# Reordered first loads, parameter units of four pairs, own staging buffers, ScalarE evacuations and early q/k/v loads in a hybrid encoder block on 8 cores

## The chip, the cores and the metric

The kernel runs on 8 cores of one Trainium2 chip. Each core has TensorE (matrix products and transposes through PSUM), VectorE, ScalarE, GpSimd and SyncE; in the views they are PE, DVE, ACT, POOL and SP. The metric is the device time of the slowest core in microseconds (us). The eight cores don't talk to one another: core c takes batch c // 2 and one half of its sequence, the second half mirrored in time, and computes 2048 of the 4096 output rows. For the recurrences it reads all 4096 positions.

## The reference

One layer, depth 1, for x of shape (4, 4096, 1024):

```
h = rms_norm(x, norm_mix_g);  proj = h @ w_in            # 1024 -> 512 q, 128 k, 128 v, 512 u
q, k = partial_rope(q), partial_rope(k)                  # first 16 of 64 dims
attn = window_attention(q, k, v, sink)                   # 8 heads, 2 kv heads, window +-128, sink logit
ys = s5_bidirectional(u, ...)                            # 32 groups of 16, 64 complex states, 2 directions
ys = gelu(ys);  ys = ys * sigmoid(ys @ w_glu)
x = x + concat(rms_norm(attn), rms_norm(ys)) @ w_out
h = rms_norm(x, norm_ffn_g)
up = depthwise_conv(h @ w_up, width 3)                   # 2 x 2816 columns
x = x + (silu(gate) * val) @ w_down
return rms_norm(x, norm_final_g)
```

The state-space part is a diagonal complex recurrence, state = lam_bar * state + B_bar u, y = Re(C state) + D u, in both directions. lam_bar = exp(lam * step), and B_bar, powers of lam_bar and their products with B and C are computed in the kernel.

## The kernel before

Every operation is handed to a small planner (`Sched`) with a stream (an engine or a DMA queue), the buffers that it reads and writes, and an estimated cost. The planner makes a list schedule from these: an operation starts when what it depends on has ended and its engine is free, and among those that could start at the same time the one first in program order goes. Each engine's order is then fixed, and semaphores guard it. On the chip each engine works through its own list in order, so an instruction that waits holds back all that is behind it. DMAs on `dsync` are issued by SyncE, those on `dpool` by GpSimd; 12 and 8 semaphores are used in turn for them. SBUF is laid out by hand in regions; a tile that is placed over an older one waits for that one's last reader.

Stage 1, the projection. The first loads are the constants (`cpk`, 520 KB), x tiles 0 and 1, w_in rows in eight tiles of 655 KB (`wst`, seven buffers), x tiles 2 and 3 in their midst, then `prm` (49 KB: a_re, a_im, log_step), `braw` and `craw`. w_in is scaled by the norm's gain, half by ScalarE, half by VectorE (L682 to L686). 32 tiles of 128 tokens follow: `norm_pair` (square sums on ScalarE, scaling on VectorE), `proj_tile` (transposes, copied into hT by ScalarE), for the first 18 tiles `qkv_block` (a 768-column product, L744; rope on VectorE; transposes; a copy into `qkst` by VectorE, L763; stores to scratch in DRAM), and group by group of eight tiles `u_tile` (512 columns, copied into U_tm by ScalarE) and `u_out` (transposes of U_tm, copied into uL by ScalarE and VectorE in turn, L729 to L732).

Between the tiles the parameters are worked out. `params` is a chain of some 75 small VectorE instructions from prm. Then come 36 units, handed out one per tile at first and two per tile at the end (L795): `g_unit` (C times powers, six VectorE instructions on 576 or 544 elements, for two pairs of groups) and `b_unit` (B times powers, six on 512, eight transposes, a ScalarE copy into `BTst`, a store to `bt_scr`), 16 of each, and four `kd_unit` (small matmuls of B and G; the result is staged in `Bp`, the same tile that `b_unit` writes, and stored to `kd_scr`). `b_unit`, `kd_unit`, `u_out` and the transposes of `qkv_block` take PSUM banks 6 and 7 in turn, in program order.

Stage 2, the scans. When w_in and hT are no longer read, SyncE loads the B factors (`BT`, eight loads) and Toeplitz blocks (`TT`, 8 loads for each quarter q of the groups, one buffer for each quarter, so that the eight follow one another). For each of 16 pairs k: `b_mm(k)` (L873), rotation and four scans on VectorE, `y_mm(k)` (L914 to L923, reads uL, TT and the G factors). b_mm(k + 1) is ordered before the scans of pair k.

Stage 3, the gate, 17 tiles of GELU, product with w_glu, sigmoid, product and sum of squares; then the norm over all of them (rsd), transposes into mixS. kT, vaug and qT are loaded in the region 58.5 to 120 KB, over the G factors (L992 to L999); the four parts of qT have one buffer. w_out comes through two tiles in a region that the gate stage used (L1026).

Stage 4: attention and output projection, 17 blocks; exponentials wait for rsd. Stages 5 and 6: up-projection, convolution and gate; down-projection and last norm. L354, L358, L364, L370, L378 and L386 are lines of helpers (activation, tensor-tensor, tensor-scalar, scalar-tensor-tensor, matmul group, transposes), L341 that of the DMA helper and L344 that of copies.

## Time and profile before

| | us |
|---|---|
| median of 3 runs (1205.78 to 1206.42) | 1205.82 |
| the profiled execution | 1206.93 |
| its span, core 0, the slowest of 8 (1194.0 to 1205.4) | 1205.4 |
| first q/k/v matmul | 44.2 |
| first unit instruction on VectorE / last | 93.7 / 278.1 |
| first b_mm / first y_mm | 290.0 / 302.8 |
| first score matmul / w_out complete on VectorE | 459.1 / 520.8 |
| feed-forward part begins | 716 |
| TensorE, VectorE, ScalarE busy over the span | 74%, 69%, 48% |

Times in the rows are us from the span's start. In a timeline a row is the start, the length, engine, line, operation, output and inputs, count, and in brackets the idle time before it with what ended it. SPq is SyncE's issue of a DMA.

### The profile page before, as it was taken

How to read it: one execution, taken by the hardware profiler on the slowest of the kernel's cores; microseconds unless marked ns; L12 is line 12 of the kernel's file. 1: busy time of each engine (PE TensorE's matmuls, PEld its weight loads, DVE VectorE, ACT ScalarE, POOL GpSimd, SP SyncE). 2: the span in 40 equal slices, each digit the busy share in tenths (PEclk: the TensorE clock that was granted, in tenths of full speed). 3: DMA queues.
4: the chain of work that ended last, by engine and by line, in shares of the span. 5: the costliest groups of instructions: out<-in, count | busy, mean ns of one | idle time of the engine just before them, and what ended most of it. 6: DMA issues, size and time to landing. Idle time of an engine off the chain costs nothing.

```text
span 1205.4 us, 18508 instructions; the slowest of 8 cores (1194.0 to 1205.4 us)
## 1 busy us (share of the span) xinstructions
PE 897.7 (74%) x5513; PEld 487.8 (40%) x5558; DVE 829.2 (69%) x1541; ACT 574.0 (48%) x991; POOL 183.8 (15%) x218
## 2 busy tenths in 40 slices
PE   0499668624555464467787859999999999599996
PEld 0266435313333231223343325555555555244443
DVE  1479987876889686756666648889888898233322
ACT  2989433214555445534454426666666666121111
POOL 0010211011000200100000004444444443100000
PEclk9999989755667686567866779999999999799999
DMA  9463311164000394622322210532223230333331
GB/s 294 131 215 125 120 45 57 62 170 102 14 1 2 66 204 115 122 96 76 118 88 70 92 49 9 74 43 36 36 36 36 36 36 1 70 114 114 120 107 71
DMA packets 53939, 101.70 MB, mean 84 GB/s; under 512 B 4832, under 2 KB 31968, under 8 KB 53712
## 3 DMA queue, kind: packets, MB, share of 16 engines
q1 hardware_dynamic: 24336, 74.40, 19.4%
q0 software_dynamic: 29504, 26.11, 13.4%
q8 instruction: 46, 0.75, 0.3%
q14 instruction: 53, 0.43, 0.1%
HBM read 92.74 MB, written 25.58 MB: 98 GB/s over the span
## 4 chain that ended last, share of the span: by engine, by line
PE 57%; DVE 15%; issue 10%; DMA 9%; ACT 7%; SPq 1%; DVEq 0%; POOL 0%; ACTq 0%; POOLq 0%
PE ps L378 48%; DVE sb L358 9%; ACT sb L354 7%; DMA sb<-q_scr 3%; PE ps L744 3%; PE ps L386 3%; PE ps L923 2%; DMA sb<-prm 2%; DMA sb<-w_out 1%; DVE sb L370 1%; DVE sb L1046 1%; DVE sb L894 1%; DMA kd_scr<-sb 1%; DVE sb L364 1%; PE ps L914 1%
## 5 line engine op out<-in xcount | busy, mean ns | idle before, releaser
L378 PE MATMUL ps<-sb,sb 128*128 128x412 bf16 (+4 forms) x3521 | 687.4, 354 | 69.0 <-ACT sb L354 39.1
L378 PEld LDWEIGHTS ps<-sb,sb 128*128 128x128 bf16 (+1 forms) x3560 | 341.8, 105 | 392.0 <-issue 135.9
L354 ACT ACTIVATE sb<-ps 128x512 bf16<-128x512 f32 (+6 forms) x303 | 212.9, 736 | 258.2 <-PE ps L378 89.7
L370 DVE SCALAR_TENSOR_TENSOR sb<-ps,sb,sb 128x410 f32<-128x410 f32 (+1 forms) x440 | 273.5, 642 | 41.8 <-ACT sb L354 21.4
L354 ACT ACTIVATE sb<-sb 128x410 f32<-128x410 f32 (+9 forms) x319 | 170.1, 539 | 207.7 <-DVE sb L358 171.7
L358 DVE TENSOR_TENSOR sb<-sb,sb 128x512 f32<-128x512 f32 (+9 forms) x347 | 212.3, 636 | 39.0 <-ACT sb L354 21.5
L358 DVE TENSOR_TENSOR sb<-ps,sb 128x512 f32<-128x512 f32 (+5 forms) x210 | 108.6, 518 | 150.9 <-PE ps L378 130.9
L386 PE MATMUL ps<-sb,sb 128*128 128x128 bf16 x942 | 91.7, 251 | 151.7 <-DVE sb L344 44.6
L354 ACT ACTIVATE sb<-ps,sb 128x410 f32<-128x410 f32 (+1 forms) x220 | 152.1, 692 | 107.4 <-PE ps L378 104.6
L358 POOL TENSOR_TENSOR sb<-sb,sb 128x410 bf16<-128x410 f32 (+1 forms) x110 | 116.2, 1056 | 363.6 <-PE ps L378 215.7
L386 PEld LDWEIGHTS ps<-sb,sb 128*128 128x128 bf16 x942 | 70.6, 112 | 182.1 <-issue 176.1
L744 PE MATMUL ps<-sb,sb 128*128 128x256 bf16 (+1 forms) x282 | 56.5, 360 | 14.3 <-DVE sb L358 13.4
L364 DVE TENSOR_SCALAR sb<-sb,sb 128x1024 bf16<-128x1024 f32 (+2 forms) x78 | 50.2, 657 | 24.4 <-DMA sb<-w_out 10.6
L354 ACT ACTIVATE sb<-sb,sb 128x1 f32<-128x1 f32 (+5 forms) x87 | 40.2, 462 | 43.1 <-DVE sb L1046 32.7
L344 DVE COPY sb<-ps 128x512 bf16<-128x512 bf16 (+3 forms) x52 | 44.4, 861 | 19.6 <-PE ps L386 17.7
L914 PE MATMUL ps<-sb,sb 128*128 128x272 bf16 x64 | 14.5, 368 | 53.3 <-DVE sb L358 53.3
L370 DVE SCALAR_TENSOR_TENSOR sb<-sb,sb,sb 128x1024 bf16<-128x1024 f32 (+1 forms) x33 | 42.4, 1283 | 12.1 <-ACT sb L354 9.0
L744 PEld LDWEIGHTS ps<-sb,sb 128*128 128x128 bf16 x288 | 29.6, 105 | 40.1 <-issue 24.3
L894 DVE TENSOR_TENSOR_SCAN sb<-sb,sb 128x128 bf16<-128x128 f32 (+1 forms) x64 | 35.7, 559 | 6.6
L341 POOL DMA_DIRECT2D sb<-w_up x22 | 19.9, 907 | 123.3 <-ACT sb L354 108.7
L1046 DVE SCALAR_TENSOR_TENSOR sb<-sb 128x512 bf16<-128x512 f32 (+1 forms) x34 | 32.5, 955 | 2.0
L923 PE MATMUL ps<-sb,sb 64*128 64x272 bf16 x256 | 31.6, 424 | 0.0
(47 smaller groups left out, 226.8 us busy)
## 6 DMA issues: line engine op xcount, KB each, us to landing
sb<-x SPq DMA_DIRECT2D x49, 512.0 KB, 4.4
sb<-w_up POOLq DMA_DIRECT2D x22, 512.0 KB, 9.1
x_scr<-sb SPq DMA_DIRECT2D x17, 512.0 KB, 2.9
sb<-x_scr SPq DMA_DIRECT2D x16, 512.0 KB, 3.7
y<-sb SPq DMA_DIRECT2D x16, 512.0 KB, 2.7
...
```

What stands on the lines that cost most here:

```text
L344: S.op(st, lambda e: e.tensor_copy(out=out, in_=in_), reads, writes, cost=(C_DVE_F + fsz(out) / C_DVE_E) * (4 if st == "pool" else 1))
L354: return e.activation(out=out, in_=in_, func=func, scale=scale, **kw)
L358: S.op(st, lambda e: e.tensor_tensor(out=out, in0=in0, in1=in1, op=op), reads, writes, cost=(C_DVE_F + fsz(out) / C_DVE_E) * (4 if st == " ...
L364: S.op(st, lambda e: e.tensor_scalar(out=out, in0=in0, scalar1=s1, scalar2=None, op0=op0), reads, writes, cost=c_)
L370: S.op("dve", lambda e: e.scalar_tensor_tensor(out=out, in0=in0, scalar=scalar, in1=in1, op0=op0, op1=op1), reads, writes, cost=C_DVE_F + ...
L378: ins = e.matmul(out, l, r, start=(i == 0), stop=(i == n - 1))
L386: ins = e.transpose(o, i_, ident)
L744: ins = e.matmul(psq[:, lo:hi], lt[kc], w_in[:, kc, lo:hi], start=(kc == 0), stop=(kc == 7))
L894: S.op("dve", lambda e, rho=rho, w_=w_, z_=z_: e.tensor_tensor_scan(out=z_, data0=rho, data1=w_, initial=0.0, op0=ALU.mult, op1=ALU.add), ...
L914: ins = e.matmul(out, uL[:, g, s, 0:128], TT[:, g, 128 - 128 * s:400 - 128 * s], start=(s == 0), stop=False, skip_group_check=True)
L923: ins = e.matmul(out, zt[i][rows, r_, c0:c0 + 128], Gt[d][rows, gq, k, m0:m0 + 17, :].rearrange("p m c -> p (m c)"), start=False, stop=(s ...
L1046: return lambda e: e.scalar_tensor_tensor(out=jk_, in0=src, scalar=1.0, in1=src, op0=ALU.mult, op1=ALU.mult, accum_out=sc[:, 0:1])
```

## The change

- First loads: the constants are packed anew, so that ident, gcol, posc, sink and ifr come first (170 of the 1015 columns); these are loaded first, then x0, x1, prm, all eight w_in tiles (an eighth buffer; they now lie partly over uL), x2, x3, craw, braw, and last the other constants with a buffer of their own (`b_cpl`).
- Units of four pairs: 8 g_units, 8 b_units, 4 kd_units, six VectorE instructions of 1152, 1088 or 1024 elements each; a b_unit makes two rounds of transposes, copy into BTst and store. They are handed out from tile 2 to tile 28 by one formula.
- Own staging buffers: kd_unit writes `kdst`; U_tm's two buffers become one; vst moves.
- The copies into qkst and all four of u_out go to ScalarE.
- BT becomes four tiles, one for each quarter; qT, kT and vaug lie over them (94.5 to 121 KB), qT with four buffers, and their loads stand behind the scans in program order, ahead of the gate stage. The up and down weights' region starts at 121 KB instead of 120.

```diff
-_CPL = (("ident", 128), ("msk", 256), ("cw", 132), ("cb", 44), ("dsk", 4), ("gcol", 8), ("gout", 8), ("posc", 18),
-        ("sink", 8), ("ifr", 8), ("m16", 16), ("m7", 1), ("sidx", 384))
+_CPL = (("ident", 128), ("gcol", 8), ("posc", 18), ("sink", 8), ("ifr", 8), ("cw", 132), ("cb", 44), ("dsk", 4),
+        ("gout", 8), ("msk", 256), ("m16", 16), ("m7", 1), ("sidx", 384))
...
+    early = CP_OFF["cw"][0]
...
+    wst, b_wst = pair_of(region(26.5, 66.5), [128, 1280], F32, "wst", 8)
...
-    U_tm = [AR.alloc([128, 32, 8, 16], BF16, b_ut[i]) for i in range(2)]
+    U_tm = [AR.alloc([128, 32, 8, 16], BF16, b_ut[0])] * 2
+    b_ut[1] = b_ut[0]
...
-    dma("dsync", cpk[:], cpk_d[:, :], writes=[b_cp])
+    dma("dsync", cpk[:, 0:early], cpk_d[:, 0:early], writes=[b_cp])
     load_x(0)
     load_x(1)
-    def load_w(kc):
-        dma("dsync", wst[kc % 7][:], win_d[kc * 128:(kc + 1) * 128, :], writes=[b_wst[kc % 7]])
-
-    for kc in range(7):
-        load_w(kc)
-        if kc == 3:
-            load_x(2)
-            load_x(3)
     dma("dsync", prm[:, 0:3, :].rearrange("p a b -> p (a b)"), prm_d[:, :], writes=[b_prm])
+    for kc in range(8):
+        dma("dsync", wst[kc][:], win_d[kc * 128:(kc + 1) * 128, :], writes=[b_wst[kc]])
+    load_x(2)
+    load_x(3)
+    dma("dsync", craw[:], ck_d[:, :, :], writes=[b_craw])
     dma("dsync", braw[:], bpk_d[:, :, :], writes=[b_braw])
-    dma("dsync", craw[:], ck_d[:, :, :], writes=[b_craw])
+    dma("dsync", cpk[:, early:CPK], cpk_d[:, early:CPK], writes=[b_cpl])
     tcopy("dve", ident[:], cst("ident"), [b_cp], [b_ident])
-    tcopy("dve", msk[:], cst("msk"), [b_cp], [b_msk])
+    tcopy("dve", msk[:], cst("msk"), [b_cpl], [b_msk])
...
-        i = nextb("m", [6, 7])
-        pb = bankb(i)
-        transposes([(pb[:, ((k * 2 + ri) * 2 + h) * 128:((k * 2 + ri) * 2 + h + 1) * 128],
-                     Bp[:, ri, k * 256 + h * 128:k * 256 + h * 128 + 128])
-                    for k in range(2) for ri in range(2) for h in range(2)], ident[:], [b_Bp, b_ident], [BK[i]])
-        acopy(BTst[:], pb, [BK[i]], [b_BTst])
-        dma("dpool", bt_d[:, dk0:dk0 + 2, :].rearrange("p a b -> p (a b)"), BTst[:], reads=[b_BTst], writes=[b_btd[d][c]])
+        for kk in range(0, 4, 2):
+            i = nextb("m", [6, 7])
+            pb = bankb(i)
+            transposes([(pb[:, ((k * 2 + ri) * 2 + h) * 128:((k * 2 + ri) * 2 + h + 1) * 128],
+                         Bp[:, ri, (kk + k) * 256 + h * 128:(kk + k) * 256 + h * 128 + 128])
+                        for k in range(2) for ri in range(2) for h in range(2)], ident[:], [b_Bp, b_ident], [BK[i]])
+            acopy(BTst[:], pb, [BK[i]], [b_BTst])
+            dma("dpool", bt_d[:, dk0 + kk:dk0 + kk + 2, :].rearrange("p a b -> p (a b)"), BTst[:], reads=[b_BTst],
+                writes=[b_btd[d][c]])
...
-        kdst = Bp[:].rearrange("p a b -> p (a b)")
-        acopy(kdst[:, 0:512], ps, [BK[i]], [b_Bp])
...
+        acopy(kdst[:, 0:512], ps, [BK[i]], [b_kdst])
...
-            if q % 2 == 0:
-                acopy(o_, i_, [BK[i]], [b_uL[q][g]])
-            else:
-                tcopy("dve", o_, i_, [BK[i]], [b_uL[q][g]])
+            acopy(o_, i_, [BK[i]], [b_uL[q][g]])
...
-        tcopy("dve", qkst[:, :, b4 * 128:b4 * 128 + 128], pb[:, 0:640].rearrange("p (c t) -> p c t", c=5), [BK[i]],
+        acopy(qkst[:, :, b4 * 128:b4 * 128 + 128], pb[:, 0:640].rearrange("p (c t) -> p c t", c=5), [BK[i]],
               [b_qkst])
...
-    for q in range(4):
-        for c in (2 * q, 2 * q + 1):
-            units += [(g_unit, (0, c)), (g_unit, (1, c)), (b_unit, (0, c)), (b_unit, (1, c))]
-        units.append((kd_unit, (q,)))
+    for c in range(4):
+        units += [(g_unit, (0, c)), (g_unit, (1, c)), (b_unit, (0, c)), (kd_unit, (c,)), (b_unit, (1, c))]
...
-            ndo = (len(units) * 1) // (32 - t) if t < 31 else len(units)
-            for _ in range(ndo):
+            if t >= 2 and units and (t - 2) * 20 >= (20 - len(units)) * 27:
                 fn, a = units.pop(0)
                 fn(*a)
...
-    BT = AR.alloc([128, 32, 2, 2, 128], BF16, [b for r in b_BT for b in r])
+    BT = [AR.alloc([128, 2, 4, 2, 2, 128], BF16, b_BT[q]) for q in range(4)]
...
+    AR = region(94.5, 121)
+    b_qT = [Buf(f"qT{c}") for c in range(4)]
+    qT = AR.alloc([128, 4, T_EXT], BF16, b_qT)
+    kT, b_kT = one(AR, [128, T_KV], BF16, "kT")
+    vaug, b_v = one(AR, [128, 18, 2, 65], BF16, "vaug")
+    dma("dsync", kT[:], ks_d[:, :], reads=b_ksd, writes=[b_kT])
+    dma("dsync", vaug[:].rearrange("p t g d -> p t (g d)"), vs_d[:, :, :], reads=b_vsd, writes=[b_v])
+    for c in range(4):
+        dma("dsync", qT[:, c, :], qs_d[:, c, 0:T_EXT], reads=b_qsd, writes=[b_qT[c]])
...
-    AR_W = region(120, 173.5)
+    AR = region(58.5, 94.5)
+    AR_W = region(121, 173.5)
```

## Rows read from the trace of the kernel before

**Rows 1.** Busy times by stretch, core 0: stretch, length, each engine, clock, DMA.
```profile
44.18:93.70 49.52, 43.22 (x311) 28.88 (x318) 34.39 (x120) 43.86 (x82) 4.97 (x8) 0.97 0.62 188
...
93.70:278.10 184.40, 115.28 (x866) 76.52 (x877) 156.56 (x276) 75.64 (x120) 24.18 (x43) 0.82 0.33 97
...
278.10:290.00 11.90, 8.54 (x88) 6.91 (x88) 4.52 (x7) 5.26 (x8) 2.76 (x5) 0.50 0.72 174
...
302.80:416.00 113.20, 63.99 (x560) 36.41 (x560) 97.09 (x148) 57.60 (x111) 1.43 (x2) 0.68 0.05 8
```

**Rows 2.** Timeline of the start, all engines.
```profile
11.74 1.36 ACT L354 ACTIVATE sb<-sb,sb 128x1280 bf16<-128x1280 f32 x1 [3.74 <-DMA sb<-w_in]
...
14.08 0.89 DVE L364 TENSOR_SCALAR sb<-sb,sb 128x1280 bf16<-128x1280 f32 x1 [7.34 <-DMA sb<-w_in]
...
26.89 1.20 ACT L354 ACTIVATE sb<-sb 128x32 f32<-128x32 f32 x2 [13.79 <-DMA sb<-prm]
...
44.18 3.88 PE L744 MATMUL ps<-sb,sb 128*128 128x512 bf16 x16 [0.59 <-DVE sb L364]
```

**Rows 3.** VectorE's groups by shape, 93.7 to 278.1 us: busy, mean ns, idle before.
```profile
L358 DVE TENSOR_TENSOR sb<-sb,sb 128x512 f32<-128x512 f32 x64 | 41.7, 687 | 2.1
...
L358 DVE TENSOR_TENSOR sb<-sb,sb 128x576 f32<-128x576 f32 x30 | 21.6, 754 | 1.1
...
L344 DVE COPY sb<-ps 128x640 bf16<-128x640 bf16 x13 | 6.3, 486 | 7.5 <-PE ps L386 7.5
L344 DVE COPY sb<-ps 128x1024 bf16<-128x1024 bf16 x5 | 6.1, 1218 | 0.0
```

**Rows 4.** VectorE's waits, 93.7 to 278.1 us: total, times, longest.
```profile
DVE sb L344 <- PE ps L386: 7.5, 3, 3.9
DVE sb L358 <- DMA kd_scr<-sb: 5.4, 2, 2.7
```

**Rows 5.** ScalarE's groups by shape, 0 to 302 us.
```profile
L354 ACT ACTIVATE sb<-ps 128x1024 bf16<-128x1024 bf16 x56 | 56.9, 1022 | 44.4 <-PE ps L386 36.0 <-DMA bt_scr<-sb 8.5
...
L354 ACT ACTIVATE sb<-ps 128x640 bf16<-128x640 f32 x18 | 12.7, 703 | 38.2 <-PE ps L744 36.8 <-PE ps L386 1.4
```

**Rows 6.** Timeline: last u tiles on TensorE, copies on ScalarE, first b_mm.
```profile
222.66 3.62 PE L378 MATMUL ps<-sb,sb 128*128 128x512 bf16 x8 [1.25 <-ACT sb L354]
...
230.23 0.60 ACT L354 ACTIVATE sb<-ps 128x512 bf16<-128x512 f32 x1 [1.13 <-PE ps L378]
231.96 0.60 ACT L354 ACTIVATE sb<-ps 128x512 bf16<-128x512 f32 x1 [1.13 <-PE ps L378]
...
290.04 2.56 PE L873 MATMUL ps<-sb,sb 128*64 128x128 bf16 x32
```

**Rows 7.** SyncE's issues after stage 1, merged.
```profile
252.66 24.30 SPq L341 DMA_DIRECT2D sb<-kd_scr  x21
```

**Rows 8.** DMA issues by tile: count, KB each, median us to landing.
```profile
sb<-bt_scr SPq DMA_DIRECT2D x8, 512.0 KB, 5.3
...
sb<-kd_scr SPq DMA_DIRECT2D x32, 100.0 KB, 2.8
sb<-q_scr SPq DMA_DIRECT2D x4, 544.0 KB, 10.5
```

**Rows 9.** ScalarE's wait for the stores, and the stores' landing times.
```profile
ACT sb L354 <- DMA bt_scr<-sb: 8.5, 2, 4.5
...
DMA to landing us min/median/max: 2.3/3.4/7.0
```

**Rows 10.** Timeline between scans and attention.
```profile
416.70 12.91 SPq L341 DMA_DIRECT2D sb<-q_scr  x2
...
459.05 4.70 PE L378 MATMUL ps<-sb,sb 64*128 64x512 bf16 x11 [7.16 <-DMA sb<-q_scr]
```

**Rows 11.** The same timeline later: w_down and w_out.
```profile
495.17 1.59 POOL L341 DMA_DIRECT2D sb<-w_down  x3
...
520.06 0.75 DVE L364 TENSOR_SCALAR sb<-sb,sb 128x1024 bf16<-128x1024 f32 x1 [2.24 <-DMA sb<-w_out]
```

More of the change, by code:

```diff
@@ L399, in build_program @@
     AR = region(0, 8.25)
-    cpk, b_cp = one(AR, [128, CPK], F32, "cpk")
+    b_cp, b_cpl = Buf("cpk"), Buf("cpl")
+    cpk = AR.alloc([128, CPK], F32, [b_cp, b_cpl])
     ident, b_ident = one(AR, [128, 128], BF16, "ident")
@@ L593, in g_unit @@
                 Gt.append(AR_G.alloc([128, 2, 16, NM[dd], 16], BF16, b_G[dd]))
-        k0, nm = 2 * c, NM[d]
+        k0, nm = 4 * c, NM[d]
         dk0 = 16 * d + k0
-        shp = [128, 2, nm, 16]
-        cr = [v3(craw[:, ri, :])[:, dk0:dk0 + 2, :].unsqueeze(2).to_broadcast(shp) for ri in range(2)]
+        shp = [128, 4, nm, 16]
+        cr = [v3(craw[:, ri, :])[:, dk0:dk0 + 4, :].unsqueeze(2).to_broadcast(shp) for ri in range(2)]
         pw = []
         for ri in range(2):
-            p_ = PW[:, 0:nm, ri, dk0:dk0 + 2]
+            p_ = PW[:, 0:nm, ri, dk0:dk0 + 4]
             if d == 1:
@@ L603, in g_unit @@
             pw.append(p_.rearrange("p m k -> p k m").unsqueeze(3).to_broadcast(shp))
-        n_ = 2 * nm * 16
-        u_, v_ = (t_[:, 0:n_].rearrange("p (k m c) -> p k m c", k=2, m=nm) for t_ in (t1, t2))
+        n_ = 4 * nm * 16
+        u_, v_ = (t_[:, 0:n_].rearrange("p (k m c) -> p k m c", k=4, m=nm) for t_ in (t1, t2))
         RG = [b_craw, b_PW]
@@ L627, in b_unit @@
             pw.append(p_.rearrange("p m k -> p k m").unsqueeze(3).to_broadcast(shp))
-        u_, v_ = (t_[:, 0:512].rearrange("p (k m c) -> p k m c", k=2, m=16) for t_ in (t1, t2))
+        u_, v_ = (t_[:, 0:1024].rearrange("p (k m c) -> p k m c", k=4, m=16) for t_ in (t1, t2))
         RG = [b_bbar, b_PW]
-        o_ = [Bp[:, ri, :].rearrange("p (k m c) -> p k m c", k=2, m=16) for ri in range(2)]
+        o_ = [Bp[:, ri, :].rearrange("p (k m c) -> p k m c", k=4, m=16) for ri in range(2)]
         tt("dve", u_, bb[0], pw[0], ALU.mult, RG, [b_t1])
@@ L669, in f @@
             return ins
-        S.op("pe", f, [b_BD] + [b_G[d][c] for d in range(2) for c in (2 * q, 2 * q + 1)], [BK[i], BK[i0]], cost=2.5)
-        kdst = Bp[:].rearrange("p a b -> p (a b)")
-        acopy(kdst[:, 0:512], ps, [BK[i]], [b_Bp])
-        tt("dve", kdst[:, 240:256], ps[:, 240:256], diagD[:, q, :], ALU.add, [BK[i], b_diagD, b_Bp], [b_Bp])
-        tt("dve", kdst[:, 512:528], ps0[:, 0:16], diagD[:, q, :], ALU.add, [BK[i0], b_diagD], [b_Bp])
-        dma("dpool", kd_d[128 * q:128 * q + 128, :], kdst[:, 0:528], reads=[b_Bp], writes=[b_kdd[q]])
+        S.op("pe", f, [b_BD] + [b_G[d][q] for d in range(2)], [BK[i], BK[i0]], cost=2.5)
+        acopy(kdst[:, 0:512], ps, [BK[i]], [b_kdst])
+        tt("dve", kdst[:, 240:256], ps[:, 240:256], diagD[:, q, :], ALU.add, [BK[i], b_diagD, b_kdst], [b_kdst])
+        tt("dve", kdst[:, 512:528], ps0[:, 0:16], diagD[:, q, :], ALU.add, [BK[i0], b_diagD], [b_kdst])
+        dma("dpool", kd_d[128 * q:128 * q + 128, :], kdst[:, 0:528], reads=[b_kdst], writes=[b_kdd[q]])
     for kc in range(8):
-        i4 = kc % 7
-        if kc == 7:
-            load_w(7)
+        i4 = kc
         if kc % 2 == 0:
@@ L686, in build_program @@
                writes=[b_win])
+    uL = AR_U.alloc([128, 32, 2, 256], BF16, [b for r in b_uL for b in r])
     b_qsd = [Buf(f"qsd{i}") for i in range(5)]
@@ L794, in build_program @@
                     u_out(t // 8 - 1)
-            ndo = (len(units) * 1) // (32 - t) if t < 31 else len(units)
-            for _ in range(ndo):
+            if t >= 2 and units and (t - 2) * 20 >= (20 - len(units)) * 27:
                 fn, a = units.pop(0)
                 fn(*a)
+    assert not units
     for j in range(8):
@@ L824, in build_program @@
             reads=[b_kdd[q]], writes=[b_T2])
[L825 removed]
+    acopy(UE[96:128, :, 31], uL[96:128, :, 0, 128], [r[2] for r in b_uL] + [b_cpl], [b_UE], scale=m7[96:128, 0:1])
     AR = region(154.5, 207.8)
@@ L991, in build_program @@
     dma("dsync", gains[:], gains_d.partition_broadcast(128), writes=[b_gains])
-    AR = region(58.5, 120)
-    qT, b_qT = one(AR, [128, 4, T_EXT], BF16, "qT")
-    kT, b_kT = one(AR, [128, T_KV], BF16, "kT")
-    vaug, b_v = one(AR, [128, 18, 2, 65], BF16, "vaug")
-    dma("dsync", kT[:], ks_d[:, :], reads=b_ksd, writes=[b_kT])
-    dma("dsync", vaug[:].rearrange("p t g d -> p t (g d)"), vs_d[:, :, :], reads=b_vsd, writes=[b_v])
-    for c in range(4):
-        dma("dsync", qT[:, c, :], qs_d[:, c, 0:T_EXT], reads=b_qsd, writes=[b_qT])
-    AR_W = region(120, 173.5)
+    AR = region(58.5, 94.5)
+    AR_W = region(121, 173.5)
     NW = 4
```

57 lines of the change are left out of this document (27 added, 30 removed).

## Prediction

> **What bounds the kernel now.** I read the profile in this order: the busy times by stretch, the timeline of the start, VectorE's instruction groups and waits in the parameter stretch, the timeline where the scans begin, and the timeline between the scans and attention. The reader should see that no single engine sets the end. Three stretches do, one after the other, and the change touches all three.
>
> At the start ScalarE stands before the first exponential of the step sizes until prm lands at 26.9 us, and the first q/k/v matmul runs at 44.2 us [rows 2]. From the first parameter unit (93.7 us) to the last one (278.1 us) VectorE is busy 156.6 of 184.4 us, ScalarE only 75.6, TensorE 115.3 [rows 1]: VectorE is the bound, and the first scan matmul (290.0 us, [rows 6]) comes 12 us after its last unit. The scans (303 to 416 us) are VectorE's too, 97.1 of 113.2 us [rows 1], and their arithmetic isn't changed. Behind them TensorE stands 7.2 us before a score matmul that waits for q; the last gate matmul stands behind it in TensorE's queue, and the norm over all gate tiles behind that [rows 10]. The feed-forward part, from about 716 us on, is untouched; I expect it to move as a block.
>
> **Part 1, the first loads.** Two w_in tiles were taken up at 11.74 and 14.08 us, so 655 KB take about 2.34 us [rows 2]. After the change there stand ahead of the first weight 87 KB of constants instead of 520 KB, and prm's 49 KB: 0.38 MB less, 1.4 us. The eighth weight should land at 10.3 + 7 x 2.34 = 26.7 us, with 0.9 us of scaling at 28. That is the lower bound of the first q/k/v matmul. Above it: x2 and x3 now follow the weights (1.05 MB, 3.7 us at the same rate), and the mask cast on VectorE waits for the second half of the constants, which comes after the C and B parameters as well (another 1.5 MB, 5 us): 36 us if those stand in front. I take 31 us (nearer the lower end, since a square and a cast block only what is queued behind them). Before, 49.5 us lay between this matmul and the first unit. Some 4.5 us of the small parameter instructions now run while weights arrive, so the first unit is due at 31 + 45 = 76 us (bounds 70 and 85) instead of 93.7.
>
> **Part 2, units of four pairs.** A 512-element unit instruction takes 687 ns, a 576-element one 754 ns [rows 3]: 1.05 ns per element and 0.151 us fixed. The 32 G and B units had 6 each, 192; now it is 96 of twice the size, which saves 96 x 0.151 = 14.5 us. No row shows an f32 instruction of 1024 or 1152 elements; between nothing and twice 0.151 each, I take the line through the two rows.
>
> **Part 3, evacuations to ScalarE.** In the unit stretch VectorE loses 13 copies of 640 (0.486 each, 6.3 us) and 5 of 1024 (1.218, 6.1 us) [rows 3]. ScalarE pays 0.703 and 1.022 for such shapes [rows 5], 14.3 us there. It is busy 75.6 of 184.4 us in that stretch, so this is covered; ahead of it (44.2 to 93.7 us) it is busy 43.9 of 49.5 [rows 1], where five more copies are 3.5 us and the cover is almost gone; part 1's upper bound holds that. In VectorE's queue the waits of these copies for TensorE go, 7.5 us [rows 4].
>
> **Part 4, own staging buffers.** Kd no longer borrows the B unit's tile, so VectorE's wait for the kd store goes, 5.4 us [rows 4]. But BTst stays one buffer and each B unit now fills it twice in a row: ScalarE's second copy waits for the first store. That is 8 new waits of about a store's landing, median 3.4 us [rows 9]. They cost nothing where other ScalarE work is queued between the halves, 27 us where none is; with ScalarE less than half busy I take none on the path, and keep the rest for a rival.
>
> VectorE's stretch is then 156.6 - 14.5 - 6.3 - 6.1 = 129.7 us of work. Of 27.8 us idle, 7.5 and 5.4 go, and I let 2.6 more go with kd's tail; 12.3 stay (bounds 5 and 28). Together 142 us: the last unit ends at 76 + 142 = 218 us instead of 278.
>
> **Part 5, the end of the stage.** It gets longer. U_tm is now one buffer: the last group's u tiles can be copied only after the transposes of group 2, and those take their PSUM banks in turn behind the last B unit. Before, the last u tiles ran from 222.7 us on, beside the units [rows 6]. After: two halves of the last unit (transposes 1.0, copy 1.0, store 3.4, copy 1.0: 6.4 us), 3 us for group 2's last transposes and copies, six u tiles (the first took 3.62 us, the copies of the others come 1.73 us apart [rows 6]: 12.3 us), a load of B factors, 5.3 us [rows 8]: 27 us, less some 3 where copies run beside transposes: 24 us (bounds 12 as before, 32). The trace shows that TensorE's clock fell to 0.50 in the last 12 us before the scans [rows 1], the lower level of 1.2 GHz, while it mostly transposed, and that matmuls brought it back within one u tile [rows 6]. The Trainium skill ("TensorE: Matmul & The Clock Gate", Part 4: PE-mode transpose) says that transposes don't count as activity for the clock; by that rule this tail starts at the lower level, and if it stayed there the sum would be 9 us worse. So b_mm(0) is due at 242 us instead of 290.
>
> The Toeplitz loads add to that. Each quarter's eight loads wait for one another, 2.8 us to landing [rows 8]; 21 of them took 24.3 us [rows 7] while before nothing waited. Now all quarters are ready when w_in is released, so the first quarter may be complete only some 28 us after the last u tile, where the first readout matmul wants it 19 us after; two pairs of scans can run ahead meanwhile. I take 4 us (bounds 0 and 10). Effective start of the scans 246: -44 us.
>
> **Part 6, q, k and v over spent B factors.** The loads no longer wait for the last readout matmul, and the q parts no longer for one another (four loads, 10.5 us each [rows 8]). They run in the scans, where the DMA engines are 5% busy [rows 1]. TensorE's 7.2 us before the scores goes [rows 10]; what is late next is the gate tiles' own round, 1.9 us each, so the whole is gained or nearly (bounds -4 and -9). w_out's loads wait for the same tiles and move along. One w_down tile now lies over Y and joins the burst that is loaded beside w_out [rows 11]: +1 us (0 to 4).
>
> **Sum.** -44 - 7.2 + 1 = -50 us. The profiled execution took 1206.9 us, 1.5 us more than its span and 1.1 more than the median; 1206.9 - 50 = 1157, as a median 1156 us. With every bound good it is 1124, with every bound bad 1201. A difference under 0.2%, 2.4 us, I call none.
>
> **The rivals.**
> - *The end stays short* (0.20). TensorE and ScalarE have over a third of the unit stretch to spare [rows 1], so all u tiles may be done beside the units, as before. For it: before, that was so. Against: the bank order above. Tail 12, no wait for Toeplitz loads, four us less idle: 20 us better, 1136; at the best bounds 1124.
> - *ScalarE's second copies cost their wait* (0.14). For it: the same wait stands in the trace twice, 8.5 us [rows 9]. Eight at 3.4 plus the issue: about 32 us worse, 1188. Against: in-between work.
> - *The start is not won* (0.09): VectorE's mask cast and ScalarE's squares take prm's place as the wait. Then 14 of the 18 us of part 1 are lost: 1170.
> - *The tail runs at the lower clock* (0.04): 1165. Against: the clock came back within one u tile [rows 6].
> - *Slower* (0.03): the single BTst buffer blocks ScalarE's queue, and the hT and q copies behind it, at the longest landing, 7.0 us [rows 9]: 8 x 7.6 with the issue, 61 us, gives 1217. It decides from 6.3 us a wait on, where the 50 us are spent; the median stands against it. Between this and the second rival lies no change (0.02).
>
> **Numbers.** The forecast has 0.48, its own range 1142 to 1170. The range 1124 to 1186 leaves out the slower cases (0.05), half of the second rival and a little of the good side. Faster 0.95, same 0.02, slower 0.03.
>
> **What would show it.** ScalarE's wait for prm should be gone and the first q/k/v matmul stand near 31 us; 96 unit instructions of 1.2 to 1.36 us; VectorE's last unit near 218 us and the first b_mm some 24 us later, with u tiles between; no wait for q behind the scans; from the feed-forward part on the same lengths as before. Wrong would be: ScalarE waits for bt_scr that add to over 10 us, TensorE waiting for kd_scr loads in the first scans beyond 10 us, or units ending after 240 us.

## The result, and the profile after

The changed kernel takes 1212.11 us (median of 5 runs) against 1205.82; the ratio is 1.0044 with a 95% interval of 1.0025 to 1.0063. It is 0.4% slower, where 1156 us and a gain were forecast. Ratios leave executions out in which one die ran at a lower clock, so below they count before medians. The profiled execution took 1208.93 us, its span is 1207.4 us, and the rows are those of core 6.

How the milestones moved in the profiled executions (us; before is core 0, after core 6):

| | before | forecast | after |
|---|---|---|---|
| first q/k/v matmul | 44.2 | 31 | 40.7 |
| first unit instruction | 93.7 | 76 | 86.4 |
| last unit instruction ends | 278.1 | 218 | 238.2 |
| first b_mm | 290.0 | 242 | 277.4 |
| first y_mm | 302.8 | not given | 325.7 |
| last y_mm ends, mean of 8 cores | 414.4 | about 370 | 421.9 |

(The last forecast is the prediction's -44 us for the scans.)

Busy times by stretch after, which answer to [rows 1] (length, PE, PEld, DVE, ACT, POOL, granted clock, DMA share, GB/s):

```profile
0.00:40.68 40.68, 2.02 (x17) 1.58 (x17) 10.34 (x43) 16.43 (x27) 2.30 (x7) 1.00 0.74 234
40.68:86.40 45.72, 39.14 (x289) 25.71 (x289) 31.10 (x103) 38.55 (x71) 5.17 (x8) 0.96 0.62 191
86.40:238.20 151.80, 108.64 (x811) 69.12 (x811) 135.66 (x170) 83.91 (x135) 24.30 (x41) 0.83 0.27 85
238.20:277.40 39.20, 26.56 (x195) 16.87 (x194) 2.03 (x6) 26.61 (x41) 3.29 (x7) 0.85 0.29 72
277.40:325.70 48.30, 8.75 (x97) 6.57 (x98) 20.64 (x30) 7.23 (x14) 0.00 (x0) 0.50 0.55 128
```

The unit stretch shrank from 184.4 to 151.8 us, and VectorE still fills it. What was gained went into the next two rows: 39 us in which VectorE does 2 us of work, and 48 us in which no engine is busy half the time. Before, the same two steps, from the last unit to the first y_mm, took 25 us; now they take 87.

The tail and the first scans on TensorE, after (start, duration, shape and count, idle time before and who ended it; u tiles are L379 with 512 columns):

```profile
239.83 1.89 PE L379 MATMUL ps<-sb,sb 128*128 128x512 bf16 x8
...
245.08 1.06 PE L387 MATMUL ps<-sb,sb 128*128 128x128 bf16 x16
...
256.41 4.03 PE L379 MATMUL ps<-sb,sb 128*128 128x512 bf16 x9 [1.75 <-ACT sb L355]
259.39 10.38 PE L379 MATMUL ps<-sb,sb 128*128 128x512 bf16 x41
270.60 1.05 PE L387 MATMUL ps<-sb,sb 128*128 128x128 bf16 x16 [0.84 <-ACT sb L355]
...
277.38 2.77 PE L867 MATMUL ps<-sb,sb 128*64 128x128 bf16 x32 [2.57 <-DMA sb<-bt_scr]
...
325.67 1.06 PE L908 MATMUL ps<-sb,sb 128*128 128x272 bf16 x4 [24.16 <-DMA sb<-kd_scr]
```

Transposes (L387), those of the last B unit and of u group 2, run from 245 to 254.7 us, behind the last unit's end at 238.2. At that end TensorE still had u tiles and the last kd_unit to do, so that the unit's transposes began 6.9 us later. The last u tiles come behind the transposes, from 256.4 to 269.8 us; in the old kernel they were over before the last unit. SyncE issues its first B factor load at 269.90. TensorE then stands 24.16 us before the first y_mm, which waits for a load from kd_scr. The chain that ended last runs through 14 such loads, one after another, from 271 to 325.5 us; two of them:

```profile
299.35 3.48 DMA sb<-kd_scr
...
302.89 3.44 DMA sb<-kd_scr
```

### The profile page after: what moved, and what is told of

Same layout as the page of the kernel before. It is cut to its first block, busy times and chain, and to the rows that moved or that the text cites. A ratio compares the mean times of both kernels' runs of the same rounds, so it can differ in the third digit from the quotient of the medians.

```text
span 1207.4 us, 18369 instructions; the slowest of 8 cores (1195.4 to 1207.4 us)
## 1 busy us (share of the span) xinstructions
PE 906.8 (75%) x5558; PEld 487.0 (40%) x5558; DVE 802.0 (66%) x1419; ACT 585.3 (48%) x1012; POOL 184.9 (15%) x218
## 4 chain that ended last, share of the span: by engine, by line
PE 59%; DVE 12%; DMA 10%; issue 10%; ACT 8%; SPq 0%; DVEq 0%; ACTq 0%; POOL 0%; POOLq 0%
PE ps L379 50%; ACT sb L355 8%; DVE sb L359 7%; DMA sb<-kd_scr 4%; PE ps L740 3%; PE ps L387 3%; PE ps L917 2%; DMA sb<-cpk 2%; DVE sb L1043 1%; DMA sb<-w_out 1%; DVE sb L371 1%; DVE sb L365 1%; PE ps L908 1%; DMA sb<-w_down 1%; DMA sb<-prm 1%
## 5 line engine op out<-in xcount | busy, mean ns | idle before, releaser
L379 PE MATMUL ps<-sb,sb 128*128 128x412 bf16 (+4 forms) x3560 | 695.7, 356 | 60.5 <-ACT sb L355 41.4
L379 PEld LDWEIGHTS ps<-sb,sb 128*128 128x128 bf16 (+1 forms) x3560 | 343.4, 105 | 391.9 <-issue 135.6
L355 ACT ACTIVATE sb<-ps 128x512 bf16<-128x512 f32 (+7 forms) x329 | 230.8, 742 | 250.8 <-PE ps L379 86.4
L371 DVE SCALAR_TENSOR_TENSOR sb<-ps,sb,sb 128x410 f32<-128x410 f32 (+1 forms) x440 | 274.7, 642 | 40.7 <-ACT sb L355 19.9
L355 ACT ACTIVATE sb<-sb 128x410 f32<-128x410 f32 (+7 forms) x319 | 169.4, 538 | 207.3 <-DVE sb L359 177.2
L359 DVE TENSOR_TENSOR sb<-sb,sb 128x512 bf16<-128x512 bf16 (+10 forms) x259 | 200.9, 799 | 80.6 <-ACT sb L355 41.7
L387 PE MATMUL ps<-sb,sb 128*128 128x128 bf16 x942 | 88.1, 245 | 125.3 <-DVE sb L365 77.2
L387 PEld LDWEIGHTS ps<-sb,sb 128*128 128x128 bf16 x942 | 68.1, 109 | 154.6 <-issue 147.4
L740 PE MATMUL ps<-sb,sb 128*128 128x256 bf16 (+1 forms) x288 | 64.3, 388 | 19.1 <-DVE sb L359 16.5
L908 PE MATMUL ps<-sb,sb 128*128 128x272 bf16 x64 | 14.9, 377 | 66.5 <-DVE sb L359 40.7
L740 PEld LDWEIGHTS ps<-sb,sb 128*128 128x128 bf16 x288 | 31.0, 112 | 50.0 <-issue 37.8
L371 DVE SCALAR_TENSOR_TENSOR sb<-sb,sb,sb 128x1024 bf16<-128x1024 f32 (+1 forms) x33 | 42.3, 1283 | 11.4 <-ACT sb L355 8.9
L908 PEld LDWEIGHTS ps<-sb,sb 128*128 128x128 bf16 x64 | 6.3, 116 | 74.1 <-issue 72.3
L867 PE MATMUL ps<-sb,sb 128*64 128x128 bf16 (+1 forms) x256 | 21.8, 346 | 18.0 <-DVE sb L359 15.4
## 6 DMA issues: line engine op xcount, KB each, us to landing
sb<-w_in SPq DMA_DIRECT2D x8, 640.0 KB, 13.5
```

The source lines that it names most:

```text
L355: return e.activation(out=out, in_=in_, func=func, scale=scale, **kw)
L359: S.op(st, lambda e: e.tensor_tensor(out=out, in0=in0, in1=in1, op=op), reads, writes, cost=(C_DVE_F + fsz(out) / C_DVE_E) * (4 if st == " ...
L371: S.op("dve", lambda e: e.scalar_tensor_tensor(out=out, in0=in0, scalar=scalar, in1=in1, op0=op0, op1=op1), reads, writes, cost=C_DVE_F + ...
L379: ins = e.matmul(out, l, r, start=(i == 0), stop=(i == n - 1))
L387: ins = e.transpose(o, i_, ident)
L740: ins = e.matmul(psq[:, lo:hi], lt[kc], w_in[:, kc, lo:hi], start=(kc == 0), stop=(kc == 7))
```

## The experiments

Each is told with its median, its ratio to the kernel before with the 95% interval, and where the scans end: the mean over the 8 cores of the profiled execution of the end of the last y_mm, 414.4 us before and 421.9 after. Rows of an experiment are those of its slowest core. No experiment changes what is computed. u_banks, on which several build, differs from the new kernel in one line.

### Toeplitz loads: one buffer, or a chain of eight?

t2_split:

```diff
-    T2, b_T2 = one(AR, [128, 32, 16], BF16, "T2")
+    b_T2 = [Buf(f"T2{q}") for q in range(4)]
+    T2 = AR.alloc([128, 32, 16], BF16, b_T2)
```

with b_T2[q] at the load and in y_mm's reads. t_split also replaces `b_T[q]` by eight buffers, one per load.

> The changed kernel with one buffer of dependences per quarter for T2, the small part of the Toeplitz factors (it was one for all four quarters); its memory is the same. Theory S (the first readout matmul waits for the T2 load of the last quarter, because T2 is one buffer, and so for nearly all 36 loads): the first y_mm moves from 325.7 us to about 300 us, TensorE's wait before it from 24.2 us to under 3, and the time from 1212 to about 1188 us. Rival C (the eight loads of one quarter, each of which waits for the one before, set the time by themselves): the first y_mm moves by less than 5 us, the time stays at 1208 to 1212. Third (VectorE's scans, of which two pairs ran ahead, set the end anyway): the wait before the first y_mm goes but the last y_mm moves by less than 10 us; 1202 to 1210.

> The changed kernel with one buffer per quarter for T2 and one for each of the eight Toeplitz loads of a quarter, so that no load waits for another on account of its buffer. Theory S (T2's single buffer is the cause): the same as with T2 alone divided, or up to 6 us better, 1182 to 1188. Rival C (the chain of eight loads is the cause): about 1188 here although T2 alone gave nothing. Third (the loads are bound by their transfer or by their queue, not by the order that buffers set): first y_mm within 5 us of 325.7, 1207 to 1212.

t2_split: 1198.29 us, 0.9901 (0.9874 to 0.9927), scans end at 408.5. t_split: 1190.86 us, 0.9827 (0.9801 to 0.9854), 402.7. TensorE's rows, of t2_split and then of t_split:

```profile
306.32 1.06 PE L909 MATMUL ps<-sb,sb 128*128 128x272 bf16 x4 [19.70 <-DMA sb<-kd_scr]
```

```profile
289.95 1.07 PE L909 MATMUL ps<-sb,sb 128*128 128x272 bf16 x4 [2.35 <-DMA sb<-kd_scr]
```

Both are causes: by the ratios, dividing T2 is worth 17 us, and undoing the chain as well 9 more. (The chain alone, with T2 left whole, was not run.) With T2 divided, the first y_mm no longer waits for the last quarter, but TensorE still stands 19.7 us, now for its own quarter's chain of eight; with the chain gone too, 2.35 us are left. SyncE shows why. Of the new kernel:

```profile
278.12 4.66 SPq L342 DMA_DIRECT2D sb<-kd_scr  x2
...
285.12 22.41 SPq L342 DMA_DIRECT2D sb<-kd_scr  x20
```

Of t_split:

```profile
270.97 4.57 SPq L342 DMA_DIRECT2D sb<-kd_scr  x8
...
279.30 4.21 SPq L342 DMA_DIRECT2D sb<-kd_scr  x8
```

Eight loads are issued in 4.6 us where two had taken as long. Each then takes longer to land (a median of 7.8 us, 3.5 in the new kernel), but eight are under way at once: the transfers weren't the limit, the order that one buffer sets was. Theory S named one of two causes, and rival C the other; neither time that they gave for t2_split, 1188 and 1208 to 1212, came.

### What put the u tiles behind the last unit?

u_banks is the new kernel with this in `u_out`:

```diff
-            i = nextb("m", [6, 7])
+            i = 4 + q % 2
```

before_u1 is the kernel before with one U_tm, before_banks the kernel before with the line above, before_u1_banks has both:

```diff
-    U_tm = [AR.alloc([128, 32, 8, 16], BF16, b_ut[i]) for i in range(2)]
+    U_tm = [AR.alloc([128, 32, 8, 16], BF16, b_ut[0])] * 2
+    b_ut[1] = b_ut[0]
```

> The changed kernel with the transposes of finished u tiles in PSUM banks 4 and 5, as used by the q/k/v matmuls, instead of in turn with the unit's transposes in banks 6 and 7. Theory B (the turn order of the banks puts the transposes of u groups 1 and 2 behind the last unit, and the single U_tm then puts the last u tiles behind them): the last u tile moves from 269.8 us to about 240 to 245, the first b_mm from 277.4 to about 250, and the time falls by 20 to 30 us, to 1182 to 1192. Rival (the single U_tm alone, or VectorE's copies, set the last u tile): less than 6 us, 1206 to 1212. Against both stands that the loads of the Toeplitz factors begin when the u tiles end, so that what is won before the first b_mm shows at the first y_mm in full.

> The kernel before with one change of the new kernel alone: U_tm, the tile that gathers a group of u before its transposes, has one buffer instead of two. Theory U (the single U_tm is what put the last u tiles behind the last unit, since they wait for the transposes of the group before): the last u tile moves from 235.8 us to behind the last unit at 278 us, the Toeplitz loads begin that much later, and the time rises by 15 to 40 us, to 1220 to 1245. Rival B (the unit order and the banks of the new kernel did it, and one U_tm would do in the old order): last u tile before 250 us, 1206 to 1210.

> The kernel before, two U_tm buffers kept, with the transposes of finished u groups in PSUM banks 4 and 5. Theory P (the turn of the banks costs only where one U_tm makes the next group's u tiles wait for those transposes): 1203 to 1208, as the kernel before. Rival Q (the turn costs by itself, in the kernel before too): below 1195.

> The kernel before_u1 (one U_tm) with the transposes of finished u groups in banks 4 and 5. Theory P (both are needed for the loss): back from 1241 to 1204 to 1212. Rival Q (one U_tm costs by itself, and the banks' gain in the new kernel came from elsewhere): 1230 to 1242.

| | two U_tm | one U_tm |
|---|---|---|
| old units, banks in turn | 1 (the kernel before), scans end 414.4 | 1.0289 (1.0266 to 1.0312), 453.5 |
| old units, banks 4 and 5 | 1.0029 (1.0005 to 1.0054), 418.8 | 0.9980 (0.9963 to 0.9998), 411.9 |
| new kernel, banks in turn | not run | 1.0044, 421.9 |
| new kernel, banks 4 and 5 | not run | 0.9627 (0.9606 to 0.9648), 374.4 |

The medians are 1241.42 us (before_u1), 1209.81 (before_banks), 1204.48 (before_u1_banks) and 1165.67 (u_banks). In the old kernel other banks by themselves gain nothing, and one U_tm with other banks costs nothing. One U_tm with the banks in turn costs 35 us. That pair is in the new kernel, and undoing its half, the banks, gives back 50 us there by the ratios (46 by the medians), twice the 20 to 30 that Theory B expected. u_banks on TensorE:

```profile
202.23 1.95 PE L379 MATMUL ps<-sb,sb 128*128 128x512 bf16 x8
205.29 1.05 PE L387 MATMUL ps<-sb,sb 128*128 128x128 bf16 x16 [1.11 <-DVE sb L359]
...
213.22 2.77 PE L867 MATMUL ps<-sb,sb 128*64 128x128 bf16 x32 [3.18 <-DMA sb<-bt_scr]
...
234.91 2.73 PE L661 MATMUL ps<-sb,sb 128*32 128x240 bf16 x40 [6.16 <-ACT sb L355]
...
259.93 1.49 PE L867 MATMUL ps<-sb,sb 128*64 128x128 bf16 x16 [19.30 <-DVE sb L359]
266.18 1.07 PE L908 MATMUL ps<-sb,sb 128*128 128x272 bf16 x4 [4.76 <-DVE sb L359]
```

The last u tile ends at 204 us, 30 us before the last unit (234.4); in the old kernel too it came before the last unit. The first b_mm runs at 213, and what ends last before the first y_mm is VectorE, not a load from kd_scr: most Toeplitz loads, T2's single buffer and all, run beside the units again. So most of the wait of the section above came from the late u tiles, and the two sections' gains don't simply add. It is hidden and not gone: in bt2 (below), where VectorE begins earlier, TensorE stands 11.11 us for kd_scr again.

### The start: the mask cast, or the loads ahead of it?

mask_late moves the mask cast on VectorE behind the units; start is u_banks with another load order:

```diff
     for kc in range(8):
         dma("dsync", wst[kc][:], win_d[kc * 128:(kc + 1) * 128, :], writes=[b_wst[kc]])
-    load_x(2)
-    load_x(3)
+        if kc == 3:
+            dma("dsync", cpk[:, early:CPK], cpk_d[:, early:CPK], writes=[b_cpl])
+            load_x(2)
+            load_x(3)
     dma("dsync", craw[:], ck_d[:, :, :], writes=[b_craw])
     dma("dsync", braw[:], bpk_d[:, :, :], writes=[b_braw])
-    dma("dsync", cpk[:, early:CPK], cpk_d[:, early:CPK], writes=[b_cpl])
```

> The changed kernel with the cast of the masks on VectorE moved from the start to behind the last unit (it waited 16.7 us for the second part of the constants). Theory M (this wait is what holds the start): first q/k/v matmul from 40.7 to about 34 us, first unit from 86.4 to about 79, the time down by 6 to 8 us, 1204 to 1206. Rival X (x2 and x3, now loaded behind the weights, hold ScalarE's squares until 28 us, and the q/k/v matmul comes when the eighth weight is scaled, whatever VectorE did): first matmul at 38 to 41 us, 1210 to 1212. Third: the start is won but the units end no earlier, since TensorE's q/k/v blocks set their pace: 1209 to 1212.

> The kernel u_banks with x2, x3 and the second part of the constants loaded behind the fourth weight instead of behind the eighth. Theory D (what stood ahead of VectorE's constants and ScalarE's square in the load queue was the start's wait, now that prm comes early): first q/k/v matmul from 40.6 us to 32 to 35, first unit from 86.9 to about 80, time from 1165.7 to 1158 to 1161. Rival W (the DMA engines were busy all the time from 10 to 30 us, so that the eighth weight only comes later by what is put ahead of it): first matmul at 37 to 41 us, 1163 to 1167. Third: the start is won but x4 and the following tiles, loaded in turn into four buffers, hold the blocks: 1162 to 1166.

mask_late: 1213.02 us, 1.0023 (1.0004 to 1.0041), scans end 422.9; nothing won. start: 1156.66 us, 0.9590 (0.9574 to 0.9607), 368.1 against u_banks' 374.4. In the new kernel, which answers to [rows 2]:

```profile
9.50 1.28 ACT L355 ACT_TABLE_LOAD   x1 [9.50 <-DMA sb<-prm]
...
29.12 1.06 ACT L355 ACTIVATE sb<-sb 128x1024 bf16<-128x1024 f32 x1 [12.18 <-DMA sb<-x]
...
30.39 1.35 ACT L355 ACTIVATE sb<-sb,sb 128x1280 bf16<-128x1280 f32 x1
...
33.57 0.29 DVE L345 CAST sb<-sb 128x256 bf16<-128x256 f32 x1 [16.69 <-DMA sb<-cpk]
...
34.64 0.89 DVE L365 TENSOR_SCALAR sb<-sb,sb 128x1280 bf16<-128x1280 f32 x1
...
40.68 4.24 PE L740 MATMUL ps<-sb,sb 128*128 128x512 bf16 x16 [0.78 <-DVE sb L359]
```

The instructions of 1280 columns scale weights. One stands behind ScalarE's square of x2, one behind VectorE's mask cast. The chain that ended last runs through the load of the second constants, so VectorE's wait was the later one:

```profile
12.46 21.02 DMA sb<-cpk
```

Five scalings were still to come at 33.6 us. They take turns on the two engines, each behind the one before, since all eight write one dependence buffer (`b_win`); that takes until 40.4 us and is read from the rows, not tested by a run.

In mask_late the next reader of the same constants, the scaling of diagD, stands there instead:

```profile
33.39 0.23 DVE L365 TENSOR_SCALAR sb<-sb 128x16 f32<-128x16 f32 x1 [17.11 <-DMA sb<-cpk]
```

In start:

```profile
18.78 0.29 DVE L345 CAST sb<-sb 128x256 bf16<-128x256 f32 x1 [7.33 <-DMA sb<-cpk]
...
32.84 4.18 PE L741 MATMUL ps<-sb,sb 128*128 128x512 bf16 x16 [0.78 <-DVE sb L359]
```

The wait for prm is gone in all three. What replaced it is not one instruction but the order of the loads: put the second constants, x2 and x3 ahead of the last four weights, and the first q/k/v matmul comes 7 us earlier on the mean of the cores (40.4 us in u_banks, 33.6), although the last weights then come later. Theory D held. Theory M wasn't put to the test, since the wait that mask_late was to remove stayed with another reader; and start moves the constants and x2 together, so no run separates the two.

### Units and evacuations, each by itself

halves is u_banks with each unit instruction cut in two (two pairs of groups each, the same elements); evac_dve is u_banks with the copies into qkst and every second copy of u_out back on VectorE, as in the old kernel.

> The kernel u_banks with each unit instruction cut into two of two pairs each: the same elements, 192 instructions instead of 96, all else as it was. The prediction's step 2 (0.151 us fixed in each instruction, and VectorE sets the unit stretch): VectorE's busy time in the stretch rises from 137.0 us by 14.5, the last unit instruction ends some 14 us later than 234.4, and the time rises from 1165.7 to 1176 to 1180. Rival (the stretch is set by the q/k/v blocks and the u tiles, not by VectorE's units): busy time up by 14.5, time up by less than 5. Second rival (the fixed part is smaller in back-to-back instructions): busy time up by less than 8.

> The kernel u_banks with the copies of the turned q and k and of every second group of u back on VectorE, as in the kernel before. The prediction's step 3 (12.4 us off VectorE in the unit stretch, covered on ScalarE, and 7.5 us of waits for TensorE in VectorE's queue): the last unit some 12 to 20 us later, time from 1165.7 to 1176 to 1186. Rival (ScalarE, which paces the blocks by its squares and copies, gains what VectorE loses): 1163 to 1170.

halves: 1177.62 us, 0.9759 (0.9738 to 0.9780), scans end 389.1, 14.7 later than u_banks. evac_dve: 1177.95 us, 0.9752 (0.9728 to 0.9775), 387.6, 13.2 later. VectorE's groups of u_banks and of halves (count | busy, mean ns | idle):

```profile
L359 DVE TENSOR_TENSOR sb<-sb,sb 128x1024 f32<-128x1024 f32 x32 | 38.0, 1221 | 0.8
...
L359 DVE TENSOR_TENSOR sb<-sb,sb 128x1152 f32<-128x1152 f32 x14 | 18.6, 1355 | 0.3
```

```profile
L359 DVE TENSOR_TENSOR sb<-sb,sb 128x512 f32<-128x512 f32 x66 | 42.9, 687 | 2.2
L359 DVE TENSOR_TENSOR sb<-sb,sb 128x576 f32<-128x576 f32 x32 | 23.1, 752 | 0.8
```

Two instructions of 687 ns do what one of 1221 does: 153 ns each saved, 14.7 us over 96, and in halves the scans end that much later. VectorE's copies in evac_dve, from 86 to 260 us:

```profile
L345 DVE COPY sb<-ps 128x1024 bf16<-128x1024 bf16 x8 | 9.7, 1215 | 0.0
L345 DVE COPY sb<-ps 128x640 bf16<-128x640 bf16 x13 | 6.3, 483 | 0.0
```

They are 16.0 us of work, and no wait for TensorE stands before them, where the kernel before had 7.5 us [rows 3]; the scans end 13.2 us later. So the work of both terms of the prediction was real and on the path. The waits that part 3 also counted don't show here, where u_out uses other banks.

### The staging of B factors

bt2 is u_banks with two BTst, one for each half of a unit. stage_y is bt2 with BTst and kdst where Y will lie, instead of under the sine tables.

```diff
-    BTst, b_BTst = one(AR, [128, 1024], BF16, "BTst")
+    BTst, b_BTst = pair_of(AR, [128, 1024], BF16, "BTst", 2)
...
-            acopy(BTst[:], pb, [BK[i]], [b_BTst])
+            acopy(BTst[kk // 2][:], pb, [BK[i]], [b_BTst[kk // 2]])
```

> The kernel u_banks with a second BTst, so that the two halves of a B unit are staged in two buffers. In u_banks ScalarE stood before the copies of the last B units until a store of 2.5 to 10 us had landed, and the first sine tables came behind them (VectorE stood 17 us before the first scan's products). Theory A (the waits for bt_scr set the start of the scans there): first y_mm from 266.2 us to 252 to 257, time from 1165.7 to 1152 to 1157. Rival T (the tables, the pool queue or the stores themselves come just as late, or the Toeplitz loads, with their single T2, are late next): first y_mm at 262 to 267, 1161 to 1167.

> The kernel bt2 with the staging tiles BTst and kdst placed where the readout tile Y will lie instead of where the sine tables will lie. In bt2 ScalarE's first sine table stood 4.1 us until the last store of B factors had landed. Theory O (the tables' memory lay over the staging tiles): this wait goes, VectorE's first scan products come some 4 us earlier than 246.8 us. As the first y_mm waited 11.1 us for kd_scr in bt2, the time moves little: 1155 to 1159, from 1159.2. Rival (the tables come behind the copies in ScalarE's queue anyway): first products at 245 to 248 us.

bt2: 1159.17 us, 0.9606 (0.9588 to 0.9624), scans end 370.4. stage_y: 1156.51 us, 0.9584 (0.9564 to 0.9604), 368.1. ScalarE's rows of u_banks:

```profile
217.41 1.02 ACT L355 ACTIVATE sb<-ps 128x1024 bf16<-128x1024 bf16 x1 [6.24 <-DMA bt_scr<-sb]
...
233.74 1.02 ACT L355 ACTIVATE sb<-ps 128x1024 bf16<-128x1024 bf16 x1 [4.72 <-DMA bt_scr<-sb]
...
245.63 1.02 ACT L355 ACTIVATE sb<-ps 128x1024 bf16<-128x1024 bf16 x1 [5.65 <-DMA bt_scr<-sb]
249.82 1.02 ACT L355 ACTIVATE sb<-ps 128x1024 bf16<-128x1024 bf16 x1 [3.16 <-DMA bt_scr<-sb]
253.76 1.28 ACT L355 ACT_TABLE_LOAD   x1 [2.92 <-DMA bt_scr<-sb]
```

Of stage_y:

```profile
231.51 1.28 ACT L355 ACT_TABLE_LOAD   x1
```

In u_banks the first sine table comes 19 us after the last unit, behind two copies that wait for stores and then for the last store itself, because the table's memory lies over the staging tile. In stage_y it comes 2.4 us after it, and the first scan products at 239.12 us (246.76 in bt2). Theory O holds for the tables. bt2 by itself gained 4 us of scan time, 6.5 of the medians and 2.5 by the ratios, where 9 to 14 were expected: TensorE then stood 11.1 us before y_mm for kd_scr, 12.9 in stage_y. The row of bt2:

```profile
261.53 1.06 PE L908 MATMUL ps<-sb,sb 128*128 128x272 bf16 x4 [11.11 <-DMA sb<-kd_scr]
```

The intervals of bt2's and u_banks' ratios overlap, so the size of its gain is uncertain.

### q, k and v alone

before_qkv is the kernel before with the q/k/v loads moved behind the scans' loop, into 94.5 to 121 KB, as in the new kernel.

> The kernel before with the last part of the change alone: q, k and v are loaded over the spent B factors while the scans run, q in four parts with a buffer each. The prediction's step 6: TensorE's 7.2 us before the scores goes, the time falls by 4 to 9 us, to 1197 to 1202. Rival (the w_out and w_down loads or the norm are late next): 1204 to 1207.

1205.57 us, 0.9996 (0.9985 to 1.0006): no gain. TensorE of the kernel before, on core 5 and on core 2, beside core 0's 7.16 us in [rows 10]:

```profile
450.56 1.66 PE L378 MATMUL ps<-sb,sb 64*128 64x512 bf16 x6 [0.72 <-DMA sb<-q_scr]
```

```profile
456.92 3.48 PE L378 MATMUL ps<-sb,sb 64*128 64x512 bf16 x7 [8.09 <-DMA sb<-q_scr]
```

Across the cores the wait is 0.72 to 8.09 us, 5.5 on average. From the last y_mm to the first score it took 42.3 us on average before and 36.8 with the early loads: there the whole 5.5 us are won. But w_out is complete on VectorE, which waits for its loads, only 2.9 us earlier (102.0 us behind the last y_mm, then 99.1), and the feed-forward part begins 2.6 us earlier (298.5, then 295.9), of which the time shows nothing outside its interval. So half of the wait was cover for what comes next, and the rival held.

### All mends together

best has u_banks' banks, start's load order, stage_y's staging and t_split's buffers.

> All mends together: u groups in banks 4 and 5, two BTst buffers that lie under Y, the second constants and x2, x3 behind the fourth weight, T2 in a buffer per quarter and the Toeplitz factors in one per load. If they add: start 9 us, second BTst 6.5, tables 4, and up to 7 of the wait for kd_scr that bt2 showed: from 1165.7 to 1138 to 1146, against 1206 before. Rival (they remove the same wait twice): 1150 to 1157.

1146.83 us, 0.9502 (0.9485 to 0.9518), scans end at 358.5: 5% faster than the kernel before and 5.4% than the changed one. It lies between the two expectations, 1 us above the sum's range; which mend gives how much of it isn't separated.

## Why the prediction was wrong, point by point

- **What bounds the kernel**, three stretches one after the other: right, but a fourth, from the last unit to the first y_mm, was 25 us long before and became the costliest.
- **Part 1, first loads**: failed. prm's wait went (ScalarE starts at 9.5 us), but the first matmul came at 40.7 us, beyond the bound of 36. The loads came as forecast: the eighth weight was issued at 7.9 us and took 18.7 to land, 26.6 where 26.7 was forecast. The rival "the start is not won" is most of what happened, with the mask cast and x2's square as it said: the first unit came 10 us later than forecast, of the 18 to be won. The step that failed is the choice of 31 in place of 36, because a square and a cast block only what is queued behind them: weight scalings were queued behind both, and five of them still had to run one after another once the second constants had landed at 33.5 us, which the bound of 36 left out. With the loads in another order 32.8 us is reached, so 31 was nearly possible, but not in this order.
- **Part 2, units**: right; 14.5 us forecast, 14.7 measured by halves.
- **Part 3, evacuations**: the work was right in size; 12.4 us forecast, 16.0 on VectorE and 13.2 in the scans' end by evac_dve. The 7.5 us of waits were taken off as well, and no run shows that they came off. The unit stretch was 151.8 us, not 142: VectorE was busy 135.7 us in it, not 129.7, and idled 16.1, not 12.3 (6.9 of it before a B unit's last step, for TensorE's transposes, where it had been 3.4). The records of neighbouring instructions overlap a little: before, the groups of this stretch add to 168.5 us where busy time was 156.6, after, they add to 144.6 where it was 135.7. So durations taken out don't come off busy time in full. Two more norm scalings of 0.75 us also fell into the stretch.
- **Part 4, own staging**: the wait for the kd store is gone. ScalarE's waits for bt_scr came to 3.3 us in all, so the second rival and the slower one, both on BTst, were wrong for this kernel. Where u_banks uncovers them they are 22.7 us (6.24 + 4.72 + 5.65 + 3.16 + 2.92).
- **Part 5, the end of the stage**: failed, and this turned the sign. It named both mechanisms, one U_tm and loads that follow one another, and mis-sized both. The tail was 39.2 us, not 24, beyond the bound of 32. The last u tiles took 13.4 us (12.3 forecast), the B factor load 7.5 to the first b_mm (5.3); but from the last unit to those u tiles passed 18.2 us (256.4 - 238.2), not 6.4 + 3, of which 6.9 passed before the unit's transposes began, behind u tiles and the last kd_unit in TensorE's queue; and the 3 us of overlap weren't there. The Toeplitz loads were given 4 us, at most 10, by counting only the first quarter's chain, 28 us from the last u tile; TensorE waited 24.2. What was missed is that y_mm also reads T2, one buffer for four quarters, and with it waits for the last one: 55.9 us (269.8 to 325.67). The first quarter's chain was mis-sized too: in t2_split, where it alone is left, it took 36.5 us (269.8 to 306.32). From first b_mm to first y_mm passed 48.3 us; two pairs of scans that ran ahead meanwhile gave some of it back (the scans end 7.5 us later, the first y_mm 20 on the mean of the cores, 301.9 to 322.3). The lower clock of the tail, a rival, came only for a short stretch (rows below this list).
- **Part 6, q, k, v**: failed in size. The wait went, as forecast, but -7.2 us was one core's wait taken for the time of all; before_qkv shows 5.5 us at the first score on the mean of the cores, 2.6 up to the feed-forward part and none in the time. The w_down tile's +1 doesn't show: from the first feed-forward matmul to the end the cores took 486.6 us before and 485.9 after on average.
- **The sum**: -44 for the start of the scans became +7.5 at their end. Of these 51 us the start is 10, the unit stretch 10 (busy time and idle time, part 3), the tail 15, and the Toeplitz loads the rest, some 16 (the first three by the rows of core 6, the sum by the mean of the cores). What the units and the evacuations were to save in work came. With the banks undone (u_banks) it is -40 (374.4), and the time 1165.7, inside the range given; that is no proof of the sum, for there the tail that was priced at 24 us isn't there, and the late start and the waits for BTst stand in its place. "Slower" was among the rivals (0.03), for ScalarE's waits on BTst; it came for another reason.

One thing is worked out, not shown: that group 2's transposes fell behind the last unit because the planner, with one U_tm and banks 6 and 7 shared with the units' transposes, ordered them so. The square of four runs shows that both are needed, and the rows show the order; the planner's own reasons weren't traced.

On the tail's clock, these are the stretches of the new kernel (length, busy times, granted clock, DMA share, GB/s):

```profile
250.00:256.40 6.40, 1.78 (x16) 1.33 (x17) 0.00 (x0) 4.13 (x6) 0.54 (x1) 0.65 0.11 41
256.40:260.00 3.60, 3.59 (x9) 1.50 (x10) 0.00 (x0) 3.12 (x5) 0.00 (x0) 0.50 0.00 0
260.00:270.00 10.00, 9.77 (x41) 5.57 (x38) 0.56 (x1) 7.33 (x15) 0.00 (x0) 0.89 0.00 0
```

The clock fell while TensorE did nothing but some transposes, was at its lower level (0.50, 1.2 GHz) for the first of the last u tiles, and came back during the others, as the prediction argued against this rival. Nine matmuls took 3.6 us there where eight had taken 1.89 at 239.83, an estimated loss of 1.5 us and not 9. That the clock fell fits what the Trainium skill ("TensorE: Matmul & The Clock Gate", Part 4: PE-mode transpose) says, that transposes don't count as TensorE being busy in the same way; but TensorE also stood idle for most of the stretch before, so this isn't a test of it.

On the loads, the Trainium skill ("DMA: Bandwidth & Descriptors", Anatomy of one DMA) gives a transfer on GpSimd's path about 2.0 us that don't depend on its size, and 436 GB/s beyond; 100 KB would be an estimated 2.2 us. These loads, issued by SyncE, took 2.8 us to landing in the kernel before [rows 8] and 3.5 in the new one. They agree in kind: T2's loads of 4 KB took 1.8 and 2.7 us, so most of a small load's time doesn't come from its size, and a chain pays it each time; t_split's rows show that issuing them without waiting takes it off the path.
